# Moving the second layer's first modulation step and prenorm into the first layer's FFN, in the prompt pass of a two-layer trunk

## The chip, the cores and the metric

The kernel runs on all 8 cores of one Trainium2 chip. No core talks to another: each has its own four prompt sequences and its own quarter of a sample sequence, and the weights are read by all. The metric is the device time in microseconds (us) of the slowest core. The profile is of one execution, taken on the slowest core (core 0); its engines are TensorE (PE, with its weight loads as PEld), VectorE (DVE), ScalarE (ACT), GpSimd (POOL) and SyncE (SP).

## What is computed

Two transformer layers are run twice with one set of weights: once over a context ("prompt") of 32 sequences of 256 tokens, once over two "sample" sequences of 1024 tokens. Cut to what matters here, one layer is

```python
def trunk_layer(x, cond, layer, common, mix, ctx_kv):
    m = jax.nn.silu(cond) @ mod_w + mod_b                      # 6 x 1024 numbers
    sh1, sc1, g1, sh2, sc2, g2 = jnp.split(m[:, None, :], N_MOD, axis=-1)
    h = rms_norm(x, norm_g[0]) * (1 + sc1) + sh1               # prenorm
    mixed, kv = mixer(h, ...)                                  # layer 0: conv + attention, layer 1: attention
    x = x + g1 * rms_norm(mixed, norm_g[1])                    # postnorm
    h = rms_norm(x, norm_g[2]) * (1 + sc2) + sh2
    gate, up = jnp.split(h @ w_gu, 2, axis=-1)
    f = (jax.nn.silu(gate) * up) @ w_down                      # FFN, 2816 hidden
    x = x + g2 * rms_norm(f, norm_g[3])                        # postnorm
```

The modulation `m` depends on the condition alone, not on `x`. The first prenorm of a layer needs `sh1` and `sc1`, the first third of `m`.

## The kernel before

**Order of the work.** A core does: part 0 of layer 0's modulation; layer 0 of the prompt; part 0 of layer 1's modulation; layer 1 of the prompt; layer 0 and layer 1 of the sample. The prompt's 1024 tokens per core are held transposed (features on partitions) as two groups g = 0, 1 of 512 columns.

**No scheduler.** Every engine executes its instructions in the order in which the Python code emits them; waits are put in where a buffer is read or written. So an instruction that waits holds up all that stands behind it on its engine.

**Weights.** All weight pieces go through a ring of three SBUF buffers of 1 MB (`NWB = 3`, line 21), in the order of a list that `plan_layer` (L400) and `plan_layer_rest` (L430) write. `next_piece` (L382) is called when PE is about to use piece p, and lets POOL issue the loads up to piece p + 2. The load of piece p + 2 writes the buffer of piece p - 1 and waits until PE has finished with that one:

```python
        while wstate["issued"] < min(len(plan), pos + NWB - hold):
            issue_piece(wstate["issued"])
```

A gate/up piece `gu` is two loads of 512 KB, a modulation piece `mod`, a query piece `q1_0`, `q1_1` one load of 1 MB, a `dn` piece one of 704 KB (sizes as they lie in SBUF in bf16; HBM holds them in float32).

**The FFN** (`ffn`, L625): 11 `gu` pieces; for each, two hidden chunks jj, for each of these both groups g, with 8 matmuls (128x128 by 128x512) for the gate and 8 for the up half, so 64 matmuls per piece. Then 8 `dn` pieces, for each both groups, 22 matmuls. The squares of the results are summed on PE against ones (EvacStats, L557), with two statistics at the end. Then `postnorm` (L576) of group 0 and of group 1: Ln and Exp on ACT, then 8 pairs of DVE instructions that write xT.

**Modulation** (`mod_steps`, L481): part 0 has 4 pieces, each with 32 matmuls of only 2 columns; at the end three short DVE instructions make the parameters.

**Prenorm** (`prenorm`, L545), per group: 8 squares of xT on ACT, 8 matmuls against ones on PE, Ln and Exp on ACT, 8 STT instructions on DVE (L321), 8 ACT instructions that write hT. At the start of layer 1 (`prompt_layer1`, L906) both groups are done one after the other, then `q1_0` is multiplied, in the order chunk cc, then group g. The GLU part of `prompt_layer0` (L775) has the same order.

Of the kernel before, what the change touches and what calls it, by code (L numbers as in the profile page):

```python
# [178 lines left out]
def build_program(stop_at=None):  # L179
# [55 lines left out]
    def sb(name, shape, dt):  # L235
        return stack.enter_context(nc.sbuf_tensor("s_" + name, list(shape), dt))

    xT = sb("xT", [128, 8, 2, 512], F32)
# [36 lines left out]
    xTb = [[Buf("xT%d_%d" % (c, g)) for g in range(2)] for c in range(8)]  # L275
# [96 lines left out]
    def add_piece(tag, parts):  # L372
        plan.append((tag, parts))
# [8 lines left out]
    def next_piece(tag, hold=0):  # L382
        pos = wstate["pos"]
        while wstate["issued"] < min(len(plan), pos + NWB - hold):
            issue_piece(wstate["issued"])
            wstate["issued"] += 1
        ptag, parts = plan[pos]
        assert ptag == tag, (ptag, tag)
        wstate["pos"] += 1
        return pos % NWB  # L390

    def wsrc(w_ap, c0, n):
        return w_ap[:, c0:c0 + n].rearrange("(c p) n -> p c n", p=128)

    def plan_mod(l, part):
        p0, p1 = (0, 4) if part == 0 else (4, 12)
        for i in range(p0, p1):
            add_piece("mod%d_%d" % (l, i), [(8, 512, 0, 512, wsrc(modw_d[l], i * 512, 512))])

    def plan_layer(kind, l, with_mod=False):  # L400
        if with_mod:
            plan_mod(l, 0)
        plan_layer_in(kind, l)
        if with_mod:
            plan_mod(l, 1)
        plan_layer_rest(kind, l)

    def plan_layer_in(kind, l):
        if l == 0:
# [17 lines left out]
            add_piece("k1", parts)  # L427
            add_piece("v1", [(8, 256, 0, 256, wsrc(wqkv_d, 1280, 256))])

    def plan_layer_rest(kind, l):  # L430
        for i in range(2):
            add_piece("out%d_%d" % (l, i), [(8, 512, 0, 512, wsrc(wout_d[l], i * 512, 512))])
        for i in range(11):
            add_piece("gu%d_%d" % (l, i), [(8, 512, 0, 256, wsrc(wgu_d[l], i * 256, 256)),
                                           (8, 512, 256, 256, wsrc(wgu_d[l], FF + i * 256, 256))])
        for c in range(8):
            add_piece("dn%d_%d" % (l, c), [(JC, 128, 0, 128,
                                            wdn_d[l][:, c * 128:(c + 1) * 128].rearrange("(j p) n -> p j n", p=128))])

    sample_first = bool(os.environ.get("MK_SAMPLE_FIRST"))  # L440
    if sample_first:
        plan_layer("sample", 0, True)
        plan_layer("sample", 1, True)
        plan_layer("prompt", 0)
        plan_layer("prompt", 1)
    else:
        plan_layer("prompt", 0, True)
        plan_layer("prompt", 1, True)
        plan_layer("sample", 0)
        plan_layer("sample", 1)  # L450

# [25 lines left out]
    def do_mod(l, part, bk=None):  # L477
        for _ in mod_steps(l, part, bk):
            pass
# [65 lines left out]
    def prenorm(l, ci, nA, nB, src_t, src_b, s0, W, d0):  # L545
        srcs = [(flat(src_t, c)[:, s0:s0 + W], colbufs(src_b, c, s0, s0 + W)) for c in range(8)]
        bk = sumsq(srcs, W)
        warm(NWARM[0])
        r = rstd_from(bk.ap[:, 0:W], bk.buf, W, 1024.0, EPS)
        for c in range(8):  # L550
            t = tmp_ring()
            STT(t.ap[:, 0:W], srcs[c][0], par(l, nA, c, ci), r.ap[:, 0:W], ALU.mult, ALU.mult,
                srcs[c][1] + [r.buf, parbuf(l, nA)], [t.buf])
            ACT(flat(hT, c)[:, d0:d0 + W], t.ap[:, 0:W], AF.Identity, [t.buf, parbuf(l, nB)], colbufs(hTb, c, d0, d0 + W),
                bias=par(l, nB, c, ci))
# [20 lines left out]
    def postnorm(l, ci, nG, g, m0, W, x0, eps, stat=None):  # L576
        srcs = [(M[:, c, g, m0:m0 + W], [Mb[c][g]]) for c in range(8)]
        bk = stat if stat is not None else sumsq(srcs, W)
        warm(NWARM[1])
        r = rstd_from(bk.ap[:, 0:W], bk.buf, W, 1024.0, eps)  # L580
        for c in range(8):
            t = tmp_ring()
            STT(t.ap[:, 0:W], srcs[c][0], par(l, nG, c, ci), r.ap[:, 0:W], ALU.mult, ALU.mult,
                [Mb[c][g], r.buf, parbuf(l, nG)], [t.buf])
            TT(xT[:, c, g, x0:x0 + W], xT[:, c, g, x0:x0 + W], t.ap[:, 0:W], ALU.add, [t.buf, xTb[c][g]], [xTb[c][g]])
# [36 lines left out]
        set_rr(range(8))  # L622
        return es

    def ffn(l, ci, groups, xoff):  # L625
        for i in range(11):
            bi = next_piece("gu%d_%d" % (l, i))
            v = wview(bi, 8, 512)
            for jj in range(2):
                j = i * 2 + jj  # L630
                for (g, W) in groups:
                    bg = nb()
                    items = [(v[:, k, jj * 128:(jj + 1) * 128], hT[:, k, g, 0:W], [wbb[bi], hTb[k][g]]) for k in range(8)]
                    mm_group(bg.ap[:, 0:W], bg.buf, items)
                    bu = nb()
                    items = [(v[:, k, 256 + jj * 128:256 + (jj + 1) * 128], hT[:, k, g, 0:W], [wbb[bi], hTb[k][g]]) for k in range(8)]
                    mm_group(bu.ap[:, 0:W], bu.buf, items)
                    t = tmp_ring()
                    ACT(t.ap[:, 0:W], bg.ap[:, 0:W], AF.Silu, [bg.buf], [t.buf])
                    hv = big[:, j * 1024 + g * 512: j * 1024 + g * 512 + W]  # L640
                    TT(hv, t.ap[:, 0:W], bu.ap[:, 0:W], ALU.mult, [t.buf, bu.buf], [hidb[j][g]])
        set_rr(range(6))
        es = EvacStats([g for (g, W) in groups], [bank(6), bank(7)])
        for c in range(8):
            bi = next_piece("dn%d_%d" % (l, c))
            v = wview(bi, JC, 128)
            for (g, W) in groups:
                bk = nb()
                items = [(v[:, j, :], big[:, j * 1024 + g * 512: j * 1024 + g * 512 + W], [wbb[bi], hidb[j][g]]) for j in range(JC)]
                mm_group(bk.ap[:, 0:W], bk.buf, items)  # L650
                ACT(M[:, c, g, 0:W], bk.ap[:, 0:W], AF.Copy, [bk.buf], [Mb[c][g]])
                es.add(bk, c, g, W)
        es.flush()
        set_rr(range(8))
        for (g, W) in groups:
            postnorm(l, ci, 5, g, 0, W, xoff, EPS, stat=es.bank[g])

    def exp_recip_mul(dst_ap, dst_bufs, v_ap, v_bufs, W):
        t = tmp_ring()
# [112 lines left out]

    ybuf = [Buf("yout%d" % i) for i in range(3)]

    def prompt_layer0(mid=None):  # L775
        ci = 0
        l = 0
        for g in range(2):
# [4 lines left out]
        for i in range(2):  # L783
            bi = next_piece("glu%d" % i)
            v = wview(bi, 8, 512)
            for cc in range(2):
                c = i * 2 + cc
                for g in range(2):
                    ba = nb()
                    mm_group(ba.ap[:, :], ba.buf, [(v[:, k, cc * 128:(cc + 1) * 128], hT[:, k, g, :], [wbb[bi], hTb[k][g]]) for k in range(8)])  # L790
                    bg = nb()
                    mm_group(bg.ap[:, :], bg.buf, [(v[:, k, 256 + cc * 128:256 + (cc + 1) * 128], hT[:, k, g, :], [wbb[bi], hTb[k][g]]) for k in range(8)])
                    glu(ba, bg, 512, [(zb_v[:, c, 2 * g:2 * g + 2, 15:271], 0, 512, [zbuf_b[c]], 2)])
# [3 lines left out]
        for c in range(4):  # L797
            for g in range(2):
                bk = nb()
# [5 lines left out]
        for c in range(4):  # L805
            for g in range(2):
                bk = nb()
# [8 lines left out]
        for tl in range(8):  # L816
            g, t0_ = tl // 4, (tl % 4) * 128
            bk = nb()
# [82 lines left out]
        ckpt("p0_out")  # L901
        handoff(mixbufs, allhid)
        ckpt("p0_norm2")
        ffn(l, ci, [(0, 512), (1, 512)], 0)

    def prompt_layer1(mid=None):  # L906
        ci = 0
        l = 1
        for g in range(2):
            prenorm(l, ci, 1, 0, xT, xTb, g * 512, 512, g * 512)  # L910
        handoff(allhid, mixbufs)
        for i in range(2):
            bi = next_piece("q1_%d" % i)
            v = wview(bi, 8, 512)
            for cc in range(4):
                c = i * 4 + cc
                for g in range(2):
                    bk = nb()
                    mm_group(bk.ap[:, :], bk.buf, [(v[:, k, cc * 128:(cc + 1) * 128], hT[:, k, g, :], [wbb[bi], hTb[k][g]]) for k in range(8)])
                    ACT(q1_v[:, c, g * 512:(g + 1) * 512], bk.ap[:, :], AF.Copy, [bk.buf], [qb[c]])  # L920
        bi = next_piece("k1")
        v = wview(bi, 8, 512)
        for kv in range(4):
            for g in range(2):
                bk = nb()
# [7 lines left out]
        for tl in range(8):  # L933
            g, t0_ = tl // 4, (tl % 4) * 128
            bk = nb()
# [301 lines left out]
    try:  # L1237
# [12 lines left out]
                  writes=[xTb[c][g] for c in range(8)])  # L1250
        do_mod(0, 0)
        ckpt("mod0")
        prompt_layer0(mid=lambda bk: mod_steps(0, 1, bk))
        ckpt("p0")
        do_mod(1, 0)
        prompt_layer1(mid=lambda bk: mod_steps(1, 1, bk))
        ckpt("p1")
        load_xsa(0)
        store_y([(0, 0, 512, 0)])
# [172 lines left out]
```

How the kernel before makes its waits and increments, by code:

```python
    def replay(self, en, e):  # L131
        eng = self.eng[en]
        for waits, fn, inc, sem in eng.ops:
            for s, v in waits:
                e.wait_ge(s.h, v)
            ins = fn(e)
            if inc:
                ins.then_inc(sem.h, inc)
# [1152 lines left out]
        @block.sync  # L1291
        def _(e):
            eng = S.eng["sp"]
            for waits, fn, inc, sem in eng.ops:
                for s, v in waits:
                    e.wait_ge(s.h, v)
                if fn is None:
                    continue
                ins = fn(e)
                if inc:
                    ins.then_inc(sem.h, inc)
```

## Time and profile before

| what | value |
|---|---|
| time, median of 2 runs | 1838.8 us (1838.67 to 1838.93) |
| time of the profiled execution | 1837.76 us |
| its span, slowest core (core 0) | 1836.2 us, so 1.6 us lie around it |
| spans of the 8 cores | 1819.5 to 1836.2 us |
| PE busy | 1392.4 us, 76% of the span |
| ACT, DVE, POOL busy | 37%, 27%, 10% |
| granted TensorE clock, mean of the span | 0.850 of full |

The span is the time from the first to the last instruction on a core. Busy time is a sum over a whole engine; it does not say whether another engine waited. The granted clock (PEclk) is the share of full speed that TensorE got: 1.00 is 2.4 GHz, 0.50 is 1.2 GHz. A window row gives its length and the busy times of PE, PEld, DVE, ACT and POOL with their instructions. A timeline row gives the start, the duration, the instruction, how many of it, and in brackets the idle time before it with what ended it. The stages of the prompt pass that matter below are, in us from the start of the span: GLU of layer 0 at 73 to 106, FFN of layer 0 at 391 to 625, the passage from layer 0 to layer 1 at 625 to 665, the query pieces at 664 to 698, FFN of layer 1 from 908.

### The profile page before, as it was taken

The page shows a single profiled execution, that of the slowest core. Times are in us where ns is not written, and L with a number is a line of the kernel's source. Part 1 is how long each engine was busy: PE and PEld are TensorE (multiplying, and loading weights), DVE is VectorE, ACT ScalarE, POOL GpSimd, SP SyncE. Part 2 cuts the span into 40 slices and gives each one's busy share as a digit, 9 for nine tenths or more (in the row PEclk, how much of TensorE's full clock was granted, in tenths as well). Part 3 has the DMA queues.
Part 4 walks back from the last instruction along what each step waited for, and adds up shares of the span by engine and source line. Part 5 has one row for each costly group of instructions (what it writes and reads, how often), then busy time and mean ns, then how long its engine had stood idle before and what let it go on. Part 6 is the DMA issues. An engine that isn't in the chain of part 4 may idle for free.

```text
span 1836.2 us, 21159 instructions; the slowest of 8 cores (1819.5 to 1836.2 us)
## 1 busy us (share of the span) xinstructions
PE 1392.4 (76%) x7222; PEld 658.9 (36%) x7312; DVE 502.3 (27%) x854; ACT 687.0 (37%) x1235; POOL 190.5 (10%) x210
## 2 busy tenths in 40 slices
PE   0596873679999666997699999279785699586655
PEld 0244660224444323443244444033221244254443
DVE  0312334341110241224422100643213410352211
ACT  1423347541112252775511112543446411455211
POOL 1000000011111110000011111000000122300121
PEclk9898885789999878557799999589887799799787
DMA  9756460046557876443355676845000399951999
GB/s 193 89 93 130 77 90 4 1 56 82 69 60 74 109 75 114 70 76 46 47 69 69 71 70 83 242 87 69 1 1 1 48 149 128 112 81 26 105 137 111
DMA packets 273191, 147.52 MB, mean 80 GB/s; under 512 B 115776, under 2 KB 262720, under 8 KB 273088
## 3 DMA queue, kind: packets, MB, share of 16 engines
q0 software_dynamic: 256992, 122.11, 54.9%
q1 hardware_dynamic: 16096, 24.07, 4.1%
q8 instruction: 61, 1.00, 0.2%
q14 instruction: 42, 0.34, 0.1%
HBM read 256.73 MB, written 11.53 MB: 146 GB/s over the span
## 4 chain that ended last, share of the span: by engine, by line
PE 65%; DMA 12%; ACT 10%; DVE 8%; issue 4%; SPq 0%; ACTq 0%; DVEq 0%; POOL 0%; another core or an unknown queue 0%; POOLq 0%
PE ps L331 65%; DVE s_tmp L321 3%; DMA s_wb<-w_gu 3%; ACT s_hT L307 3%; DMA s_wb<-w_down 3%; ACT s_tmp L307 2%; DVE s_xT L311 2%; ACT s_sqr L307 2%; DMA s_wb<-modw 2%; DVE s_tmp L311 1%; DMA v<-s_stg 1%; ACT s_rstd L307 1%; DMA s_M<-xsa 1%; DMA s_ropeEs<-ropeEs 1%; DMA k0T<-s_stg 1%
## 5 line engine op out<-in xcount | busy, mean ns | idle before, releaser
L331 PE MATMUL ps<-s_hT,s_wb 128*128 128x512 bf16 (+2 forms) x3209 | 697.0, 374 | 59.1 <-DMA s_wb<-w_gu 26.4
L331 PEld LDWEIGHTS ps<-s_hT,s_wb 128*128 128x128 bf16 x3264 | 324.5, 101 | 421.2 <-issue 113.6
L307 ACT ACTIVATE s_tmp<-ps 128x512 f32<-128x512 f32 (+1 forms) x211 | 118.1, 562 | 470.6 <-PE ps L331 454.9
L331 PE MATMUL ps<-s_sqr,s_ones 128*128 128x512 bf16 (+2 forms) x233 | 104.3, 470 | 195.7 <-ACT s_sqr L307 194.0
L331 PE MATMUL ps<-s_big,s_wb 128*128 128x512 bf16 (+1 forms) x1038 | 222.7, 370 | 19.2 <-DMA s_wb<-w_down 17.5
L311 DVE TENSOR_TENSOR s_big<-s_tmp,ps 128x512 bf16<-128x512 f32 (+1 forms) x132 | 84.8, 643 | 366.5 <-PE ps L331 366.5
L321 DVE SCALAR_TENSOR_TENSOR s_tmp<-s_M,s_mpar,s_rstd 128x512 f32<-128x512 f32 (+1 forms) x112 | 78.1, 707 | 374.4 <-ACT s_rstd L307 374.4
L119 POOL DMA_DIRECT2D s_wb<-w_gu x88 | 77.0, 880 | 765.6 <-PE ps L331 764.7
L307 ACT ACTIVATE s_pbig<-ps 128x512 bf16<-128x512 f32 x224 | 124.8, 596 | 80.4 <-PE ps L331 79.4
L331 PEld LDWEIGHTS ps<-s_big,s_wb 128*128 128x128 bf16 x1056 | 105.7, 101 | 130.5 <-issue 23.9
L307 ACT ACTIVATE s_M<-ps 128x512 f32<-128x512 f32 (+1 forms) x96 | 53.9, 561 | 244.8 <-PE ps L331 244.7
L331 PE MATMUL ps<-s_big,s_diag 128*128 128x256 bf16 (+1 forms) x617 | 109.8, 327 | 31.3 <-DVE s_diag L311 31.0
L331 PEld LDWEIGHTS ps<-s_sqr,s_ones 128*128 128x128 bf16 x240 | 24.5, 103 | 262.6 <-issue 254.3
L331 PE MATMUL ps<-s_big 64*128 64x256 bf16 (+1 forms) x368 | 92.3, 355 | 32.1 <-ACT s_stg L307 31.4
L331 PE MATMUL ps<-s_pbig,s_big 128*128 128x256 bf16 (+1 forms) x364 | 93.4, 351 | 15.1 <-DVE s_hT L311 14.5
L331 PE MATMUL ps<-s_pbig,s_ones 128*128 128x256 bf16 (+1 forms) x368 | 96.3, 356 | 0.3 <-issue 0.2
L307 ACT ACTIVATE s_sqr<-s_xT 128x512 bf16<-128x512 f32 (+2 forms) x104 | 56.3, 576 | 91.6 <-PE ps L331 44.2
L331 PEld LDWEIGHTS ps<-s_big,s_diag 128*128 128x128 bf16 x620 | 59.2, 105 | 62.3 <-issue 51.5
L307 ACT ACTIVATE s_hT<-s_tmp,s_mpar 128x512 bf16<-128x512 f32 (+2 forms) x120 | 74.9, 679 | 17.5 <-DVE s_tmp L321 17.5
L321 DVE SCALAR_TENSOR_TENSOR s_tmp<-s_xT,s_mpar,s_rstd 128x512 f32<-128x512 f32 (+2 forms) x104 | 64.0, 687 | 60.5 <-ACT s_rstd L307 60.3
L331 PE MATMUL ps<-s_sc,s_wb 128*128 128x2 bf16 x768 | 23.3, 164 | 68.1 <-DMA s_wb<-modw 45.3
L119 POOL DMA_DIRECT2D s_wb<-w_down x32 | 43.0, 1344 | 237.7 <-PE ps L331 221.3
(71 smaller groups left out, 835.2 us busy)
## 6 DMA issues: line engine op xcount, KB each, us to landing
s_wb<-w_gu POOLq DMA_DIRECT2D x88, 512.0 KB, 7.9
s_wb<-modw POOLq DMA_DIRECT2D x24, 1024.0 KB, 9.4
s_wb<-w_down POOLq DMA_DIRECT2D x32, 704.0 KB, 7.8
s_wb<-w_out POOLq DMA_DIRECT2D x8, 1024.0 KB, 8.8
s_wb<-w_in POOLq DMA_DIRECT2D x6, 1024.0 KB, 9.4
s_xT<-xp SPq DMA_DIRECT2D x2, 2048.0 KB, 31.3
s_wb<-w_in POOLq DMA_DIRECT2D x8, 512.0 KB, 12.6
s_wb<-w_qkv POOLq DMA_DIRECT2D x4, 1024.0 KB, 17.1
```

What stands on the lines that cost most here:

```text
L119: eng.ops.append((waits, (lambda e, o=out_ap, i=in_ap: e.dma_start(out=o, in_=i)), 16, tb.dsem))
L307: S.op("act", lambda e, o=out, i=in_, f=func, s=scale, b=bias: e.activation(out=o, in_=i, func=f, bias=b, scale=s), reads, writes)
L311: S.op("dve", lambda e, o=out, a=a, b=b, op=op: e.tensor_tensor(o, a, b, op), reads, writes)
L321: S.op("dve", lambda e, o=out, a=a, sc=scalar, b=b, op0=op0, op1=op1: e.scalar_tensor_tensor(o, a, sc, b, op0, op1), reads, writes)
L331: S.op("pe", lambda e, o=out, l=lhsT, r=rhs, st=start, sp=stop: e.matmul(o, l, r, start=st, stop=sp), reads, writes, inc=True)
```

## The change

Three things are done, all in the prompt pass.

1. Part 0 of layer 1's modulation (4 `mod` pieces, 128 small matmuls, 3 DVE instructions) is emitted inside layer 0's FFN, between the `gu` pieces 5 and 6 (`mid_hook`), and its 4 pieces stand at that place in the list of loads.
2. Layer 1's prenorm of a group is emitted right after layer 0's last postnorm of the same group (`after_group`): postnorm 0, prenorm 0, postnorm 1, prenorm 1, where it was postnorm 0, postnorm 1, modulation, prenorm 0, prenorm 1.
3. In the `gu` pieces of every FFN, in the GLU pieces of layer 0 and in the query pieces of layer 1, the loop over the groups is put outside the loop over the chunks: each piece is first used for all of group 0, then for all of group 1. (With one group, as in the sample pass, the order stays.)

```diff
-    def plan_layer_rest(kind, l):
+    def plan_layer_rest(kind, l, next_mod=None):
         for i in range(2):
             add_piece("out%d_%d" % (l, i), [(8, 512, 0, 512, wsrc(wout_d[l], i * 512, 512))])
         for i in range(11):
+            if i == 6 and next_mod is not None:
+                plan_mod(next_mod, 0)
             add_piece("gu%d_%d" % (l, i), [(8, 512, 0, 256, wsrc(wgu_d[l], i * 256, 256)),
...
-        plan_layer("prompt", 0, True)
-        plan_layer("prompt", 1, True)
+        plan_layer("prompt", 0, True, next_mod=1)
+        plan_layer("prompt", 1, True, first_mod=False)
...
-    def ffn(l, ci, groups, xoff):
+    def ffn(l, ci, groups, xoff, mid_hook=None, after_group=None):
         for i in range(11):
+            if i == 6 and mid_hook is not None:
+                mid_hook()
             bi = next_piece("gu%d_%d" % (l, i))
             v = wview(bi, 8, 512)
-            for jj in range(2):
-                j = i * 2 + jj
-                for (g, W) in groups:
+            for (g, W) in groups:
+                for jj in range(2):
+                    j = i * 2 + jj
                     bg = nb()
...
         for (g, W) in groups:
             postnorm(l, ci, 5, g, 0, W, xoff, EPS, stat=es.bank[g])
+            if after_group is not None:
+                after_group(g)
...
-            for cc in range(2):
-                c = i * 2 + cc
-                for g in range(2):
+            for g in range(2):
+                for cc in range(2):
+                    c = i * 2 + cc
...
-        ffn(l, ci, [(0, 512), (1, 512)], 0)
-
-    def prompt_layer1(mid=None):
+        if fuse_next:
+            ffn(l, ci, [(0, 512), (1, 512)], 0, mid_hook=lambda: do_mod(1, 0),
+                after_group=lambda g: prenorm(1, ci, 1, 0, xT, xTb, g * 512, 512, g * 512))
+        else:
+            ffn(l, ci, [(0, 512), (1, 512)], 0)
+
+    def prompt_layer1(mid=None, skip_prenorm=False):
...
-        for g in range(2):
-            prenorm(l, ci, 1, 0, xT, xTb, g * 512, 512, g * 512)
+        if not skip_prenorm:
+            for g in range(2):
+                prenorm(l, ci, 1, 0, xT, xTb, g * 512, 512, g * 512)
         handoff(allhid, mixbufs)
...
-            for cc in range(4):
-                c = i * 4 + cc
-                for g in range(2):
+            for g in range(2):
+                for cc in range(4):
+                    c = i * 4 + cc
...
-        prompt_layer0(mid=lambda bk: mod_steps(0, 1, bk))
+        prompt_layer0(mid=lambda bk: mod_steps(0, 1, bk), fuse_next=True)
         ckpt("p0")
-        do_mod(1, 0)
-        prompt_layer1(mid=lambda bk: mod_steps(1, 1, bk))
+        prompt_layer1(mid=lambda bk: mod_steps(1, 1, bk), skip_prenorm=True)
```

On PE the 704 gate/up matmuls of layer 0's FFN (`s_hT` by `s_wb`) stood in one run; the modulation's are the rows on `s_sc`:

```order
 L331 MATMUL ps<-s_hT,s_wb 128x512 x8
 L331 MATMUL ps<-s_sqr,s_ones 128x512 x10
-L331 MATMUL ps<-s_hT,s_wb 128x512 x704
+L331 MATMUL ps<-s_hT,s_wb 128x512 x384
+L331 MATMUL ps<-s_sc,s_wb 128x2 x128
+L331 MATMUL ps<-s_hT,s_wb 128x512 x320
 L331 MATMUL ps<-s_big,s_wb 128x512 x44
```

They are now cut after six pieces (384 matmuls) by the 128 small ones; POOL's loads of the four `mod` pieces have moved to the same place, between the 12th and the 13th `gu` load.

On PE at the passage from layer 0 to layer 1, `s_big` are the last `dn` matmuls, the rows on `s_sqr` the statistics and sums of squares:

```order
 L331 MATMUL ps<-s_big,s_wb 128x512 x22
-L331 MATMUL ps<-s_sqr,s_ones 128x512 x2
-L331 MATMUL ps<-s_sc,s_wb 128x2 x128
-L331 MATMUL ps<-s_sqr,s_ones 128x512 x16
+L331 MATMUL ps<-s_sqr,s_ones 128x512 x18
 L331 MATMUL ps<-s_hT,s_wb 128x512 x192
 L331 MATMUL ps<-s_wb,s_hT 128x256 x64
```

The modulation is gone from here, and the sums of both groups (16) still stand ahead of the first query matmul.

On ACT at the same passage, each pair `s_tmp`, `s_rstd` is the Ln and Exp of one norm, `s_sqr` the squares and `s_hT` the last step of a prenorm:

```order
 L307 ACTIVATE s_tmp<-ps 128x512
 L307 ACTIVATE s_rstd<-s_tmp 128x512
-L307 ACTIVATE s_tmp<-ps 128x512
-L307 ACTIVATE s_rstd<-s_tmp 128x512
-L307 ACTIVATE s_sqr<-s_xT 128x512 x8
-L307 ACTIVATE s_tmp<-ps 128x512
-L307 ACTIVATE s_rstd<-s_tmp 128x512
-L307 ACTIVATE s_hT<-s_tmp,s_mpar 128x512 x8
+L307 ACTIVATE s_sqr<-s_xT 128x512 x8
+L307 ACTIVATE s_tmp<-ps 128x512
+L307 ACTIVATE s_rstd<-s_tmp 128x512
+L307 ACTIVATE s_hT<-s_tmp,s_mpar 128x512 x8
```

The Ln and Exp of group 1's postnorm, second before, now stand behind the whole prenorm of group 0; on DVE the eight STT of prenorm 0 stand between the two postnorms in the same way.

## Rows read from the trace of the kernel before

**Rows 1.** Window of layer 0's FFN: five busy times, PEclk, DMA share, GB/s.
```profile
399.00:625.00 226.00, 224.83 (x1026) 102.48 (x1048) 30.18 (x44) 43.66 (x75) 26.52 (x26) 1.00 0.61 73
```
**Rows 2.** Timeline of PE at the passage: start, duration, instructions, [idle before].
```profile
620.29 4.91 PE L331 MATMUL ps<-s_big,s_wb 128*128 128x512 bf16 x21
...
626.74 1.74 PE L331 MATMUL ps<-s_sc,s_wb 128*128 128x2 bf16 x64
636.69 0.99 PE L331 MATMUL ps<-s_sc,s_wb 128*128 128x2 bf16 x32 [8.21 <-DMA s_wb<-modw]
643.89 0.99 PE L331 MATMUL ps<-s_sc,s_wb 128*128 128x2 bf16 x32 [6.20 <-DMA s_wb<-modw]
...
664.27 2.15 PE L331 MATMUL ps<-s_hT,s_wb 128*128 128x512 bf16 x8
```
**Rows 3.** Timeline of ACT: norms at the passage, then the query chunks' copies.
```profile
627.70 0.60 ACT L307 ACTIVATE s_tmp<-ps 128x512 f32<-128x512 f32 x1
...
654.23 5.36 ACT L307 ACTIVATE s_hT<-s_tmp,s_mpar 128x512 bf16<-128x512 f32 x8 [4.63 <-DVE s_tmp L321]
...
677.67 0.60 ACT L307 ACTIVATE s_big<-ps 128x512 bf16<-128x512 f32 x1 [1.19 <-PE ps L331]
...
698.39 0.60 ACT L307 ACTIVATE s_big<-ps 128x512 bf16<-128x512 f32 x1 [1.19 <-PE ps L331]
```
**Rows 4.** Timeline of DVE at the passage.
```profile
629.18 0.75 DVE L321 SCALAR_TENSOR_TENSOR s_tmp<-s_M,s_mpar,s_rstd 128x512 f32<-128x512 f32 x1 [82.18 <-ACT s_rstd L307]
...
651.92 0.69 DVE L311 TENSOR_TENSOR s_xT<-s_xT,s_tmp 128x512 f32<-128x512 f32 x1
...
653.39 5.39 DVE L321 SCALAR_TENSOR_TENSOR s_tmp<-s_xT,s_mpar,s_rstd 128x512 f32<-128x512 f32 x8
```
**Rows 5.** Timeline of POOL at the passage: the issues of the loads.
```profile
625.75 0.88 POOL L119 DMA_DIRECT2D s_wb<-modw  x1 [9.05 <-PE ps L331]
628.54 0.88 POOL L119 DMA_DIRECT2D s_wb<-modw  x1 [1.92 <-PE ps L331]
629.88 0.88 POOL L119 DMA_DIRECT2D s_wb<-w_qkv  x1 [0.46 <-issue]
```
**Rows 6.** DMA issues from 625 to 660: size of one, median us from issue to landing.
```profile
s_wb<-w_qkv POOLq DMA_DIRECT2D x2, 1024.0 KB, 19.6
```
**Rows 7.** Timeline of PE in layer 1: out projection and FFN, after a norm.
```profile
868.47 5.86 PE L331 MATMUL ps<-s_hT,s_wb 128*128 128x512 bf16 x16
...
908.55 7.81 PE L331 MATMUL ps<-s_hT,s_wb 128*128 128x512 bf16 x23
```
**Rows 8.** Window in the start of layer 0's FFN (columns as in rows 1).
```profile
392.00:394.00 2.00, 2.00 (x7) 0.61 (x5) 1.28 (x2) 1.05 (x2) 0.00 (x0) 0.50 0.00 0
```
**Rows 9.** Timeline of DVE: postnorm and prenorm of group 1 ahead of layer 0's FFN.
```profile
377.88 0.75 DVE L321 SCALAR_TENSOR_TENSOR s_tmp<-s_M,s_mpar,s_rstd 128x512 f32<-128x512 f32 x1 [17.04 <-ACT s_rstd L307]
...
388.94 0.69 DVE L311 TENSOR_TENSOR s_xT<-s_xT,s_tmp 128x512 f32<-128x512 f32 x1
...
392.71 5.39 DVE L321 SCALAR_TENSOR_TENSOR s_tmp<-s_xT,s_mpar,s_rstd 128x512 f32<-128x512 f32 x8 [3.08 <-ACT s_rstd L307]
```
**Rows 10.** Timeline of PE at the start of layer 0's FFN.
```profile
390.99 7.12 PE L331 MATMUL ps<-s_hT,s_wb 128*128 128x512 bf16 x21
...
399.06 41.17 PE L331 MATMUL ps<-s_hT,s_wb 128*128 128x512 bf16 x187 [0.29 <-ACT s_hT L307]
```
**Rows 11.** Timeline of PE in the GLU of layer 0.
```profile
73.41 4.54 PE L331 MATMUL ps<-s_hT,s_wb 128*128 128x512 bf16 x18
...
81.55 18.66 PE L331 MATMUL ps<-s_hT,s_wb 128*128 128x512 bf16 x77 [0.26 <-ACT s_hT L307]
```
**Rows 12.** Timeline of ACT: the last sigmoid of that GLU.
```profile
106.04 0.60 ACT L307 ACTIVATE s_tmp<-ps 128x512 f32<-128x512 f32 x1 [2.86 <-PE ps L331]
```
**Rows 13.** Timeline of PE in the last FFN of the sample pass.
```profile
1727.81 6.25 PE L331 MATMUL ps<-s_hT,s_wb 128*128 128x256 bf16 x32 [6.82 <-DMA s_wb<-w_gu]
...
1764.26 5.12 PE L331 MATMUL ps<-s_hT,s_wb 128*128 128x256 bf16 x32 [3.58 <-DMA s_wb<-w_gu]
```

More of the change, by code:

```diff
@@ L398, in plan_mod, with plan_layer @@
             add_piece("mod%d_%d" % (l, i), [(8, 512, 0, 512, wsrc(modw_d[l], i * 512, 512))])
-    def plan_layer(kind, l, with_mod=False):
-        if with_mod:
+    def plan_layer(kind, l, with_mod=False, first_mod=True, next_mod=None):
+        if with_mod and first_mod:
             plan_mod(l, 0)
@@ L405, in plan_layer @@
             plan_mod(l, 1)
-        plan_layer_rest(kind, l)
+        plan_layer_rest(kind, l, next_mod)
     def plan_layer_in(kind, l):
@@ L773, in build_program, with prompt_layer0 @@
     ybuf = [Buf("yout%d" % i) for i in range(3)]
-    def prompt_layer0(mid=None):
+    def prompt_layer0(mid=None, fuse_next=False):
         ci = 0
```

## The prediction

> **What bounds the kernel now.** I read the timeline of each engine around the three places that the change touches. The reader is to see two unlike stretches. In layer 0's FFN PE is the bound: in the 226 us window it is busy for 224.8, at full clock, and no row shows it waiting, while the DMA engines are busy for 0.61 of the time [rows 1]. At the passage to layer 1 the bound is the chain of norms on ACT and DVE: the last `dn` matmuls end at 620.29 + 4.91 = 625.2 us [rows 2], the DVE then works without a gap from 629.18 to 652.6 on the two postnorms and goes on with prenorm 0 at 653.39 [rows 4]. The modulation lies beside this: PE waits 8.21 and 6.20 us for its third and fourth piece [rows 2], but both matmul groups are over at 644.9, before the DVE is free. So it costs next to nothing today. What follows it, the sums of prenorm 0, would save time only if the DVE could take up prenorm 0 earlier.
>
> Full-speed pace: the query copies at 677.67 and 698.39 are 12 groups of 8 matmuls apart [rows 3], so 20.72 / 96 = 0.216 us per matmul, and a `gu` piece of 64 takes 13.8.
>
> **Part 1, the modulation inside the FFN: a cost.** What is added there is 32 small matmuls four times, 0.99 us each or less [rows 2], and four loads of 1 MB. What decides is when the pieces land. The ring has three buffers, and the load of the third `mod` piece writes the buffer of `gu` piece 5, so POOL cannot issue it before PE has ended that piece. Call that moment E. The first two pieces have been issued 27.6 and 13.8 us before E and are there. The same happens today with the last `dn` piece in the place of `gu` 5, and E at 625.2: POOL issues the third piece at 625.75, the fourth at 628.54, and then the piece that comes after, today `q1_0`, at 629.88 [rows 5]. PE gets the third at 636.69, which is E + 11.5, the fourth at 643.89, E + 18.7 [rows 2], and the piece after lands 19.6 us after its issue [rows 6], at 649.5, E + 24.3. In the changed kernel that piece is `gu` 6, of the same 1 MB, and PE has nothing else to do in between. Nothing hides this: the FFN is where PE is the bound. I put the PE stall, with the 128 small matmuls in it, at 24.3 us. Bounds: not under 18.7 + 0.99 = 19.7 (`gu` 6 landing with the fourth piece), and not over 32.8, three loads that take 10.94 each (625.75 to 636.69) without overlap. `gu` 7 is issued when PE is done with the third piece, about E + 12.5, and would land some 7.3 us after `gu` 6 (in the last FFN, where loads set the pace, PE's `gu` starts at 1727.81 and 1764.26 are five pieces apart [rows 13]), long before PE ends `gu` 6; the queue then catches up.
>
> After such a gap PE starts slowly: two microseconds into layer 0's FFN, after the norms, the granted clock is 0.50 [rows 8], and after the same gap in layer 1 the first 16 matmuls take 5.86 us [rows 7] where 16 x 0.216 = 3.5 is the pace. So `gu` 6 loses 2.4 us more (between 0, if the small matmuls kept the clock up, and twice that). Part 1: 24.3 + 2.4 = 26.7 us, between 20 and 37.
>
> One rule of the Trainium skill gives another price. "DMA: Bandwidth & Descriptors", section "Bandwidth", fits a load by GpSimd as 2.0 us plus its bytes at 436 GB/s for one core alone. Counted on the 2 MB of float32 that such a piece reads, an estimate by that page is 6.8 us for the third piece and 4.8 for each behind it, so E + 17 in the place of E + 24.3. The trace disagrees, with 10.94 us for the first on eight loading cores, and I keep the rows; by the rule the result below would be 7 us lower.
>
> **Part 2, the passage: a small gain.** The norms of both groups stay on ACT and DVE, only interleaved. Built from rows: postnorm 0 starts on DVE at 629.18 as today [rows 4]. From the start of a postnorm to the start of the same group's prenorm STT it is 392.71 - 377.88 = 14.83 us where nothing else disturbs it [rows 9], so STT 0 at 644.0. From there to the last hT it is 654.23 + 5.36 - 653.39 = 6.2 [rows 3, 4], so ACT is free at 650.2. Only now come Ln and Exp of postnorm 1, which stand behind all this on ACT: 629.18 - 627.70 = 1.5 us until the DVE starts [rows 3, 4], at 651.7 (today the DVE goes on without a break). Its last sum on PE follows, and the matmuls behind it: today's FFN starts 390.99 - 377.88 = 13.1 us after its postnorm [rows 9, 10]. So the first query matmul is at 664.8, against 664.27 today [rows 2]; it cannot be earlier, as the sums of group 1 stand ahead of it on PE. hT of group 1 is complete at 651.7 + 14.8 + 6.2 = 672.7. The new loop order gives PE 32 matmuls of group 0 first: 5.86 for the first 16 [rows 7] and 16 x 0.216 make 9.3 us, to 674.1, so group 1 is no longer waited for. 96 more take 20.7: end at 694.8, against 698.4 today [rows 3]. Gain 3.6 us, between 0 (if the chain is some us longer) and 5. The query loads now come during the `dn` pieces and are in time, as the `mod` pieces are today.
>
> **Part 3, the loop order elsewhere: small gains.** It pays where PE waits for hT of group 1. Layer 0's FFN starts at 390.99, and by 399.06 22 matmuls are done [rows 10]; with 32 of group 0 in hand, 16 + (8.07 - 5.86) / 0.216 = 26 would be: 0.9 us. FFN of layer 1: 23 in 7.81 us today [rows 7], 25 then: 0.4 us. GLU: 18 in the first 4.54 us from 73.41, then 14 x 0.216 = 3.0, so 32 at 81.0, just when group 1 is there (the stream starts at 81.55 [rows 11]); 96 more give 101.7, against 106.0 today [rows 12]: 4.3 us, and not under 2.6, the 12 matmuls that would be done by 81.5 beyond today's 18 and five single ones. Nothing is added by the swap: each matmul loads its own weights in either order. Sum 5.6, between 3 and 7.
>
> **The sum.** +26.7 - 3.6 - 5.6 = +17.5 us. The profiled execution took 1837.8, 1.0 below the median of 1838.8, so 1855.3 by its own time and 1856 on the median's scale. With all bounds against each other it is 20 - 12 = +8 to 37 - 3 = +34.
>
> **Rivals.**
> A. The stall is hidden after all: the `mod` pieces and `gu` 6 are in SBUF when PE comes to them, and PE pays 4 x 0.99 = 4 us. Then 4.0 - 9.2 = -5.2, 1834 us. For it: PE's small matmuls are short, and the DMA engines idle for 0.39 of the FFN [rows 1]. Against it: an idle DMA engine does not help while the buffer is taken, and today's POOL rows show the issue only after PE's release [rows 5]. The point from which the kernel is not slower is a cost of part 1 of 9.2 us.
> B. The backlog lasts: the three loads do not overlap (stall 32.8, restart 2.4), and `gu` 7 and 8 are late too by some us each, as the small `gu` runs wait for loads in the last FFN [rows 13]. 35 - 9.2 = +26 and 5 for the second: 1870 us. For it: eight cores load at once. Against it: 13.8 us of PE work per piece against 7.3 per load.
> C. The passage gains much more, since prenorm 0 no longer waits for the modulation: if the queries of group 0 could start at 650.2, PE would finish its 32 matmuls by 659.5 and then wait for hT of group 1 until 672.7, with 96 matmuls left, 693.4. That is 1.4 us better than forecast, 1854 us; the late end is group 1's either way.
> D. After the gap the clock stays at 0.50 for the five `gu` pieces left: 5 x 13.8 = 69 us more, 1925. The rows speak against it: layer 0's FFN starts at 0.50 [rows 8] and runs at 1.00 from 399 on [rows 1].
>
> **How the numbers follow.** The forecast 0.72, A 0.07, B 0.13, C 0.06, D 0.02; C's time lies within the forecast's range. The forecast's own range is 1849 to 1864. For 8 in 10 I reach a part of the way to A and B: 1844 to 1868. Within 2% of the time before (1802 to 1876), about what a measurement of this kernel can tell from no change, lie the forecast, A and most of B: 0.95. Slower by over 2% is D and the tail of B: 0.04. Faster by over 2%, 37 us, has no mechanism here: 0.01.
>
> **What would show it.** In the profile after: PE waits of some 10, 6 and 5 us for `modw`, `modw` and `w_gu` in the middle of layer 0's FFN, its window some 27 us longer, and a clock of 0.50 at the end of the gap; no PE wait for `modw` at the passage, but from the last `dn` matmul to the first query matmul still about 39 us; on ACT the Ln of postnorm 1 after hT of group 0; query pieces and GLU without single matmuls that wait for `s_hT`. The prediction is wrong if the FFN gap is under 15 or over 35 us, or if the queries start before 655.

## The result, and the profile after

| what | before | changed |
|---|---|---|
| median of all runs | 1839.6 us (8 runs) | 1860.3 us (9 runs) |
| ratio, changed to before | | 1.0108, 95% interval 1.0095 to 1.0122 |
| spans of the cores in the profiled execution | 1819.5 to 1836.2 us | 1836.5 to 1857.2 us |

The change makes the kernel 1.1% slower, some 20 us, where 17.5 were forecast. Some executions fall into a slower state, in which one die shows a lower clock; the ratios are those of the executions outside it. The profile after is of core 6, the slowest.

The gap that the prediction put into layer 0's FFN is in the timeline of PE, after the change:

```profile
459.70 13.76 PE L331 MATMUL ps<-s_hT,s_wb 128*128 128x512 bf16 x62
473.30 1.74 PE L331 MATMUL ps<-s_sc,s_wb 128*128 128x2 bf16 x64
485.12 1.00 PE L331 MATMUL ps<-s_sc,s_wb 128*128 128x2 bf16 x32 [10.08 <-DMA s_wb<-modw]
492.17 0.99 PE L331 MATMUL ps<-s_sc,s_wb 128*128 128x2 bf16 x32 [6.05 <-DMA s_wb<-modw]
500.21 39.95 PE L331 MATMUL ps<-s_hT,s_wb 128*128 128x512 bf16 x170 [7.05 <-DMA s_wb<-w_gu]
```

`gu` piece 5 ends at E = 473.3. The first two modulation pieces are there, PE waits 10.08, 6.05 and 7.05 us for the next three, and `gu` 6 starts at 500.21, E + 26.9. The first two waits are those of [rows 2], 8.21 and 6.20, moved to a place where nothing covers them. POOL's timeline says why:

```profile
446.38 0.87 POOL L119 DMA_DIRECT2D s_wb<-modw  x1 [12.07 <-PE ps L331]
460.19 0.87 POOL L119 DMA_DIRECT2D s_wb<-modw  x1 [12.94 <-PE ps L331]
474.00 0.87 POOL L119 DMA_DIRECT2D s_wb<-modw  x1 [12.94 <-PE ps L331]
475.10 0.87 POOL L119 DMA_DIRECT2D s_wb<-modw  x1 [0.22 <-PE ps L331]
476.19 1.75 POOL L119 DMA_DIRECT2D s_wb<-w_gu  x2 [0.22 <-issue]
```

The first two loads go out 27 and 13 us ahead of E, the third at 474.00, when PE lets go of `gu` 5's buffer, and two more right behind it. This answers to [rows 5]; behind E the fourth `mod` load and the first of `gu` 6 go out 1.5 and 1.8 us sooner than their counterparts there.

Windows of the restart (length; busy us of PE, PEld, DVE, ACT, POOL; clock; DMA share; GB/s):

```profile
498.00:500.00 2.00, 0.00 (x0) 0.14 (x2) 0.00 (x0) 0.00 (x0) 0.00 (x0) 0.50 1.34 162
500.00:502.00 2.00, 1.79 (x5) 0.67 (x5) 0.00 (x0) 0.00 (x0) 0.00 (x0) 0.50 1.27 151
502.00:504.00 2.00, 2.00 (x6) 0.66 (x5) 0.00 (x0) 0.39 (x1) 0.00 (x0) 0.50 1.24 143
504.00:506.00 2.00, 2.00 (x8) 0.83 (x7) 0.00 (x0) 0.21 (x1) 0.00 (x0) 0.71 1.31 170
506.00:508.00 2.00, 2.00 (x11) 0.88 (x9) 0.69 (x1) 0.00 (x1) 0.00 (x0) 1.00 1.45 195
```

PE is busy again from 500.2 on, at half clock until about 505, with 5 to 8 matmuls per 2 us where 11 record at full clock. This is [rows 8] again.

The passage after the change, in PE's timeline, the last down-projection matmuls and the first of the queries:

```profile
646.86 4.91 PE L331 MATMUL ps<-s_big,s_wb 128*128 128x512 bf16 x22
...
691.64 43.70 PE L331 MATMUL ps<-s_hT,s_wb 128*128 128x512 bf16 x188
```

ACT's timeline there, from the table load ahead of postnorm 0 to the first key copy:

```profile
652.97 1.28 ACT L307 ACT_TABLE_LOAD   x1
...
671.44 5.36 ACT L307 ACTIVATE s_hT<-s_tmp,s_mpar 128x512 bf16<-128x512 f32 x8 [0.95 <-DVE s_tmp L321]
676.71 0.58 ACT L307 ACTIVATE s_tmp<-ps 128x512 f32<-128x512 f32 x1
...
723.62 0.60 ACT L307 ACTIVATE s_stg<-ps 128x512 f32<-128x512 f32 x1 [1.13 <-PE ps L331]
```

And the DVE's, the STT of prenorm 0, the start of postnorm 1, the STT of prenorm 1:

```profile
670.60 5.39 DVE L321 SCALAR_TENSOR_TENSOR s_tmp<-s_xT,s_mpar,s_rstd 128x512 f32<-128x512 f32 x8 [3.08 <-ACT s_rstd L307]
678.53 0.75 DVE L321 SCALAR_TENSOR_TENSOR s_tmp<-s_M,s_mpar,s_rstd 128x512 f32<-128x512 f32 x1 [2.54 <-ACT s_rstd L307]
...
693.36 4.73 DVE L321 SCALAR_TENSOR_TENSOR s_tmp<-s_xT,s_mpar,s_rstd 128x512 f32<-128x512 f32 x7 [3.08 <-ACT s_rstd L307]
```

From the last down-projection matmul (651.8) to the first query matmul it is 39.9 us, against 39.1 before [rows 2]. The Ln of postnorm 1 (676.71) stands behind hT of group 0, and the DVE, which worked without a break before [rows 4], now idles 3.08, 2.54 and 3.08 us. What is gained comes later: the 188 recorded query and key matmuls run as one row, with no single ones that wait for `s_hT`.

**Two measures for what follows**, each worked out from rows of ACT and PE on all 8 cores. *FFN window*: from ACT's table load at the first Silu of layer 0's FFN to the next table load (the Ln of postnorm 0). *Passage*: from that table load to the first copy of a key chunk into `s_stg`, one chunk after the last query matmul (here 723.62 - 652.97 = 70.65). Before, the FFN window is 227.5 us on every core and the passage 73.7.

| kernel | FFN window, mean | passage, mean |
|---|---|---|
| before | 227.5 | 73.7 |
| changed | 254.8 (250.2 to 257.7) | 70.5 |
| loop order alone | 226.4 | 68.3 |
| changed, old loop order | 255.3 | 74.5 |
| changed, pieces spread | 229.6 | 70.5 |
| changed, four loads left out | 232.8 | 70.6 |
| changed, dummy matmuls in the gap | 252.6 | 70.1 |
| loop order, sums first | 226.4 | 64.1 |
| pieces spread, old order of norms | 229.6 | 66.5 |

### The profile page after: what moved, and what is told of

Same layout as the page of the kernel before. It is cut to its first block, busy times and chain, and to the rows that moved or that the text cites. A ratio compares the mean times of both kernels' runs of the same rounds, so it can differ in the third digit from the quotient of the medians.

```text
span 1857.2 us, 21166 instructions; the slowest of 8 cores (1836.5 to 1857.2 us)
## 1 busy us (share of the span) xinstructions
PE 1386.3 (75%) x7223; PEld 657.6 (35%) x7312; DVE 502.6 (27%) x854; ACT 687.6 (37%) x1235; POOL 190.1 (10%) x210
## 4 chain that ended last, share of the span: by engine, by line
PE 65%; DMA 13%; ACT 9%; DVE 8%; issue 4%; SPq 0%; ACTq 0%; DVEq 0%; POOL 0%; another core or an unknown queue 0%; POOLq 0%
PE ps L331 65%; DMA s_wb<-w_gu 4%; DMA s_wb<-w_down 3%; DVE s_tmp L321 3%; DVE s_xT L311 3%; ACT s_tmp L307 2%; ACT s_hT L307 2%; ACT s_sqr L307 2%; DMA s_wb<-modw 2%; DVE s_tmp L311 1%; DMA v<-s_stg 1%; ACT s_rstd L307 1%; DMA k0T<-s_stg 1%; DMA s_ropeEs<-ropeEs 1%; DMA s_M<-xsa 1%
```

## The experiments

**The loop order alone.** The kernel before, with the three loops swapped:

```diff
-            for jj in range(2):
-                j = i * 2 + jj
-                for (g, W) in groups:
+            for (g, W) in groups:
+                for jj in range(2):
+                    j = i * 2 + jj
```

> The kernel before with only the new loop order (group outside chunk) in the GLU, gate/up and query pieces; the modulation and the norms stay at the passage. Theory (the loop order is what gains, the modulation was hidden at the passage): layer 0's FFN window, from its first Silu table load to the next table load, 1 us shorter than the 227.5 of before, from that table load to the one of layer 1's FFN 3 to 4 us shorter than 289.5 (mean over the cores), GLU to attention 3 us shorter; 8 to 9 us in all, 1830 to 1832. Rival (moving the modulation is what shortens the passage, the loops are worth nothing): 1838 to 1840.

Measured: ratio 0.9959, interval 0.9935 to 0.9983; FFN window 1.1 us shorter, GLU to attention (from ACT's table load at the GLU to the next one) 3.4 in the mean over the cores, passage 5.4. The rival falls: this third of the change gains by itself, without the other two.

**Without the loop order.** The changed kernel with the swaps undone.

> The changed kernel with the old loop order: only the modulation in the FFN and the interleaved norms. Theory: the FFN window 27 to 28 us longer than before, the passage not shorter (group 1's hT is complete at about the same time after the last down-projection matmul, 47 us), 1866 to 1868. Rival (interleaved norms without the modulation shorten the passage by themselves): passage 3 us shorter, 1861 to 1863.

Measured: ratio 1.0169 (1.0152 to 1.0186), FFN window 27.8 us longer than before, passage 74.5. So the interleaved norms without the modulation between them do not shorten the passage, they lengthen it by 0.8 us, and the rival falls. The median, 1871.8 us, lies 4 us above the expected range.

**The pieces spread over the FFN.** Same loads, same matmuls, other places:

```diff
-            if i == 6 and next_mod is not None:
-                plan_mod(next_mod, 0)
+            if i in (2, 4, 6, 8) and next_mod is not None:
+                m = i // 2 - 1
+                add_piece("mod%d_%d" % (next_mod, m), [(8, 512, 0, 512, wsrc(modw_d[next_mod], m * 512, 512))])
...
+            set_rr(range(7))
+            mh = mid_hook(bank(7))
...
-            if i == 6 and mid_hook is not None:
-                mid_hook()
+            if i in (2, 4, 6, 8) and mh is not None:
+                next(mh, None)
```

> The changed kernel with the four modulation pieces spread: one after each of gate/up pieces 1, 3, 5 and 7, in the list of loads too, in a PSUM bank of its own. The loads and matmuls are the same in number. Theory (what costs is that the ring of three lets only two of five consecutive pieces be loaded ahead): PE waits for no load in the FFN, each piece costs its 1 us of small matmuls; FFN window 230 to 232, total 1835 to 1838. Rival (the four extra loads cost their 7.3 us each wherever they stand, for the DMA engines are short): FFN window about 255, total 1858 to 1862.

Measured: FFN window 229.6, ratio 0.9977 (0.9965 to 0.9989). In PE's timeline, of this kernel, the modulation costs its own 0.8 us each time (445.30 to 446.10) and no wait for `modw` is left:

```profile
417.68 27.79 PE L331 MATMUL ps<-s_hT,s_wb 128*128 128x512 bf16 x128
445.30 0.94 PE L331 MATMUL ps<-s_sc,s_wb 128*128 128x2 bf16 x32
446.10 27.79 PE L331 MATMUL ps<-s_hT,s_wb 128*128 128x512 bf16 x128
```

The DMA engines had room for the four loads; what they lacked was a free buffer in time. The rival (7.3 us per load wherever it stands), which asks for a window of about 255, is out by 25 us.

**The loads left out.**

```diff
-            if i == 6 and next_mod is not None:
-                plan_mod(next_mod, 0)
...
-            bi = next_piece("mod%d_%d" % (l, i))
+            bi = fixed if fixed is not None else next_piece("mod%d_%d" % (l, i))
```

> The changed kernel without the four loads of layer 1's first modulation part: its 128 small matmuls stand at the same place in the FFN and multiply with gate/up piece 5, which is still in its buffer (that third of the modulation is so left out of the computation). Theory: the wait is all loads; FFN window 230 to 231, total 1835 to 1837. Rival (the small matmuls, or the break they make in the gate/up stream, cost it): FFN window over 240, total over 1845.

Measured: FFN window 232.8, the same on every core to within 0.1; the profiled execution took 1839.4 us, 2.4 above the expected range. The wait is gone, so it was all loads. But the window is 2 us over the expected 231, and PE's rows show why. First this kernel's timeline of PE behind `gu` 5 and at the start of the down projection:

```profile
473.51 3.66 PE L331 MATMUL ps<-s_sc,s_wb 128*128 128x2 bf16 x128
477.37 23.00 PE L331 MATMUL ps<-s_hT,s_wb 128*128 128x512 bf16 x97 [0.20 <-issue]
...
549.01 7.28 PE L331 MATMUL ps<-s_big,s_wb 128*128 128x512 bf16 x32 [0.94 <-DVE s_big L311]
```

Then its windows behind `gu` 5 (columns as above):

```profile
475.00:477.00 2.00, 2.00 (x74) 2.00 (x71) 0.00 (x0) 0.00 (x0) 0.00 (x0) 1.00 0.00 0
477.00:479.00 2.00, 1.80 (x12) 0.90 (x11) 0.53 (x3) 0.00 (x0) 0.41 (x1) 0.77 0.00 0
479.00:481.00 2.00, 2.00 (x7) 0.66 (x5) 0.00 (x0) 0.60 (x1) 1.34 (x2) 0.50 0.00 0
481.00:483.00 2.00, 2.00 (x10) 0.90 (x9) 0.44 (x1) 0.00 (x0) 0.00 (x0) 0.88 0.78 84
```

The clock falls to 0.50 behind 3.66 us of two-column matmuls, with a pause of 0.2 us only before `gu` 6. The second reason is the wait of 0.94 us. The FFN takes the 8 PSUM banks in turn (`nb`) for its 88 gate and up results, and the down projection always starts with bank 0. By this count the last of the 88 lies in bank 7, but in bank 0 when the modulation has taken one bank out of turn, and then PE must wait until the DVE has read it. The wait of 0.94 us stands on all 8 cores of the three kernels with the count moved by one (changed, old loop order, loads left out) and on no core of the others.

The window less the small matmuls is 229.1, against 226.4 with the loop order alone. Of these 2.7 us, 0.9 is that wait, and 1.8 is left for the clock.

**Dummy matmuls in the gap.**

```diff
+        if fill is not None:
+            warm(fill[4])
...
             bi = next_piece("mod%d_%d" % (l, i))
             v = wview(bi, 8, 512)
+            if fill is not None:
+                warm(fill[i])
```

with `fill` = 0, 0, 42, 24, 28.

> The changed kernel with dummy matmuls (ones by a mask, 128x512, into a bank that nobody reads) put into the three waits inside the FFN: 42 ahead of the third modulation piece, 24 ahead of the fourth, 28 behind it, 20.3 us of them at 0.216 us each. Theory (the half clock after the gap costs 2.4 us on top of the loads): the granted clock stays at 1.00 through the gap, gate/up piece 6 starts when it did, FFN window 2 to 3 us shorter than the changed kernel's 254.8 (mean over the cores, which scatter from 250 to 258), so the window minus the gap before gate/up piece 6 is 226 to 227 instead of 229. Rival (the slow start is no matter of the clock, or the dummies delay the pieces): that difference stays at 229 or the gap grows.

Measured (one run, 1864.8 us), in the timeline of PE of this kernel's slowest core (`s_mask1t` by `s_ones` are the dummies):

```profile
475.82 9.23 PE L331 MATMUL ps<-s_mask1t,s_ones 128*128 128x512 bf16 x42
486.60 0.94 PE L331 MATMUL ps<-s_sc,s_wb 128*128 128x2 bf16 x32 [1.55 <-DMA s_wb<-modw]
...
495.65 7.89 PE L331 MATMUL ps<-s_mask1t,s_ones 128*128 128x512 bf16 x28
503.38 8.80 PE L331 MATMUL ps<-s_hT,s_wb 128*128 128x512 bf16 x40
```

Two windows of the same core, in the gap and behind it:

```profile
484.00:494.00 10.00, 7.19 (x61) 3.38 (x59) 0.00 (x0) 0.00 (x0) 0.87 (x1) 1.00 1.14 149
...
500.00:504.00 4.00, 4.00 (x20) 1.77 (x19) 0.00 (x0) 0.00 (x0) 0.00 (x0) 1.00 1.27 152
```

`gu` 6 starts at full clock (from 494 to 500 the mean is 0.72 on this core, so the clock was down for a part of that stretch, and up again in time). From the first small matmul to `gu` 6 the gap is 23.5 to 29.2 us, mean 26.2, against 20.4 to 28.9, mean 25.0, in the changed kernel: 1.2 us more. In part the rival is right here: on four cores, this one among them, both loads of `gu` 6 had landed 1.5 to 2.3 us before the last 28 dummies were done, so these held it up, and PE's row at 503.38 shows no wait for a load. The window less the gap is 226.4 on every core, against 228.8 to 230.2, mean 229.8. Not all of these 3.4 us are the clock's. At the start of the down projection the changed kernel has the wait for bank 0, here in PE's timeline of core 6:

```profile
572.62 5.55 PE L331 MATMUL ps<-s_big,s_wb 128*128 128x512 bf16 x25 [0.94 <-DVE s_big L311]
```

The kernel with the dummies has not, since their three runs take three banks more. Its row on its slowest core:

```profile
572.45 7.93 PE L331 MATMUL ps<-s_big,s_wb 128*128 128x512 bf16 x36
```

So the half clock cost 3.4 - 0.9 = 2.4 us (3.35 - 0.94 before rounding), and dummies give that back; the loads they can't hasten.

**Sums first.** The kernel before with the loop order, and in `prompt_layer1`:

```diff
-        for g in range(2):
-            prenorm(l, ci, 1, 0, xT, xTb, g * 512, 512, g * 512)
+        prenorm_pair(l, ci, 1, 0, xT, xTb)
...
+    def prenorm_pair(l, ci, nA, nB, src_t, src_b):
...
+        for g in range(2):
...
+            bk = sumsq(srcs, 512)
+            rs.append(rstd_from(bk.ap[:, :], bk.buf, 512, 1024.0, EPS))
...
+        for g in range(2):
+            for c in range(8):
...
+                STT(t.ap[:, :], ss[g][c][0], par(l, nA, c, ci), rs[g].ap[:, :], ALU.mult, ALU.mult,
...
+                ACT(hT[:, c, g, :], t.ap[:, :], AF.Identity, [t.buf, parbuf(l, nB)], [hTb[c][g]],
```

> The kernel before with the new loop order, and at the passage the prenorms of layer 1 reordered another way: sums of squares and Ln, Exp of both groups first, then the STT and hT steps of group 0, then of group 1. The modulation stays at the passage. Theory (what bounds the passage is the idle time of the DVE between the STT of group 0 and of group 1, 7.3 us before): that idle time is gone, the queries start about 3 to 4 us earlier than in the kernel with the loop order alone and do not wait for group 1; from the table load of layer 0's last postnorm to that of layer 1's FFN 6 to 8 us shorter than 289.5, total 1826 to 1829. Rival (PE or the loads of the query pieces bound the start): no shorter than with the loop order alone, 1830 to 1832.

Measured: ratio 0.9920 (0.9894 to 0.9945), the lowest of all; passage 64.1, 9.6 us under before. The stretch between the two table loads is 9.1 us shorter than 289.5, more than expected; the median of 1831.9 lies over the expected range, on a chip on which the kernel before took 1847.3. The DVE's timeline at the passage in the kernel with the loop order alone (core 0):

```profile
644.00 5.39 DVE L321 SCALAR_TENSOR_TENSOR s_tmp<-s_xT,s_mpar,s_rstd 128x512 f32<-128x512 f32 x8
656.68 5.39 DVE L321 SCALAR_TENSOR_TENSOR s_tmp<-s_xT,s_mpar,s_rstd 128x512 f32<-128x512 f32 x8 [7.29 <-ACT s_rstd L307]
```

And in this one (core 0):

```profile
649.36 10.69 DVE L321 SCALAR_TENSOR_TENSOR s_tmp<-s_xT,s_mpar,s_rstd 128x512 f32<-128x512 f32 x16
```

The 7.29 us of idle DVE between the two groups is gone: 16 STT in one run. On core 2 the first query matmul comes 30.9 us after the table load (652.99 - 622.12), 7.0 earlier than with the loop order alone (652.26 - 614.39 = 37.9), twice what was expected (7.5 in the mean over the cores). The passage gains only 4.2 of it. PE's timeline at the first query matmuls, and ACT's at the hT that they read (core 2):

```profile
652.99 9.34 PE L331 MATMUL ps<-s_hT,s_wb 128*128 128x512 bf16 x20 [2.17 <-ACT s_hT L307]
```

```profile
652.14 9.89 ACT L307 ACTIVATE s_hT<-s_tmp,s_mpar 128x512 bf16<-128x512 f32 x16
```

The queries now run up against ACT: the first eight matmuls come about 0.61 us apart, as ACT writes hT (9.89 / 16 = 0.62), where the pace is 0.216, some 3 us in all. The ten behind them run at half clock (the granted clock is 0.50 from 653 to 661), some 2 us. This is a version that beats both kernels, and it leaves the modulation at the passage.

**Pieces spread, norms in the old order.** The spread kernel without `after_group`; `prompt_layer1` does both prenorms behind both postnorms.

> The kernel with the spread modulation pieces and the new loop order, but layer 1's prenorms back behind both postnorms, as before the change. Theory (interleaving the norms lengthens the passage by about 2 us, since postnorm 1 stands behind prenorm 0 on ACT and DVE): from the table load of layer 0's last postnorm to that of layer 1's FFN 4 to 5 us shorter than 289.5, against 2.3 with interleaving; total 1833 to 1836. Rival (the interleaving is what gains at the passage): 0 to 1 us shorter, 1837 to 1839.

Measured: passage 66.5, against 70.5 with interleaving; ratio 0.9948 (0.9930 to 0.9966). The stretch named in the expectation is 5.4 us shorter (2.3 with interleaving), a little more than expected; the median, 1838.4 us, lies 2.4 over the expected range, on the chip on which the kernel before took 1847.3. So interleaving costs 4.0 us. Not quite half of it is the chain itself: the first query matmul comes 691.64 - 652.97 = 38.7 us after the table load in the changed kernel, and 658.39 - 621.54 = 36.9 here. Timelines of ACT and of PE, of this kernel (core 2):

```profile
621.54 1.28 ACT L307 ACT_TABLE_LOAD   x1
...
658.39 13.97 PE L331 MATMUL ps<-s_hT,s_wb 128*128 128x512 bf16 x64
```

The clock differs too. Windows at the start of the queries, of the changed kernel:

```profile
684.00:691.00 7.00, 2.20 (x4) 0.42 (x4) 5.87 (x9) 3.03 (x5) 0.00 (x0) 0.50 0.00 0
691.00:693.00 2.00, 1.74 (x5) 0.73 (x6) 0.00 (x0) 1.09 (x3) 0.00 (x0) 0.50 0.00 0
693.00:695.00 2.00, 2.00 (x6) 0.66 (x5) 1.64 (x3) 1.05 (x3) 0.00 (x0) 0.50 0.00 0
```

Of this kernel:

```profile
654.00:658.00 4.00, 3.46 (x7) 0.73 (x7) 0.00 (x0) 4.00 (x8) 0.00 (x0) 0.53 0.00 0
658.00:660.00 2.00, 1.91 (x10) 0.97 (x10) 0.00 (x0) 1.26 (x3) 0.00 (x0) 1.00 0.00 0
```

When interleaved, the sums of group 1 follow the DVE one by one, PE is busy for 2.2 of 7 us, and the queries start at half clock; in the old order the eight sums run in one go (3.46 of 4 us), and the queries start at full clock. That the sums run in one go is not enough, though. With the loop order alone they do so too, and the queries (from 654.88 on) still start at half clock. PE's timeline and windows of that kernel (core 0):

```profile
650.87 4.22 PE L331 MATMUL ps<-s_sqr,s_ones 128*128 128x512 bf16 x8 [15.12 <-ACT s_sqr L307]
...
653.00:655.00 2.00, 2.00 (x6) 0.55 (x6) 0.00 (x0) 1.36 (x3) 0.00 (x0) 0.50 0.00 0
655.00:657.00 2.00, 2.00 (x8) 0.74 (x7) 0.32 (x1) 1.23 (x2) 0.00 (x0) 0.64 0.00 0
```

Why the clock comes back earlier in one of these two kernels stays open.

## Why the prediction was right, point by point

- *Part 1, the stall of 24.3 us:* the gap, from the first small matmul to `gu` 6, is 25.0 us in the mean (20.4 to 28.9 by core). The mechanism, the ring of three, is shown from both sides: spread `mod` pieces wait for nothing, and without the loads the gap is 3.7. Rival A, that the stall is hidden, is out. So is B for its larger part: it is 7.4 us in the mean (8.0 on core 6) from the fourth piece to `gu` 6, where 5.6 were taken from the rows of `q1_0`, but PE waits for no `gu` piece behind that. That the size fits to 0.7 us is partly luck. The third and fourth piece came at E + 10.8 and 17.6 in the mean, ahead of the forecast 11.5 and 18.7, and this hid most of the later `gu` 6. And 19.6 is the median of two loads: `q1_0` itself took 20.4 on the core that was read, and over the eight cores of the kernel before it lands 21.6 to 25.6 us behind E.
- *The restart of 2.4 us:* right, in kind and in size: 2.4 in the mean, once the 0.9 us for bank 0 is taken off. The prediction did not have that wait. The 16 matmuls of [rows 7] were measured behind a stretch in which PE ran a sum every 1.5 us, so the size need not have carried over. D is out, the clock is back after some 5 us.
- *The fit for loads of the Trainium skill* ("DMA: Bandwidth & Descriptors"; the fit stands in the section "Anatomy of one DMA — SWDGE (gpsimd) path", not in "Bandwidth") would have made the stall 17 us by the prediction's estimate. The measured 25.0, with eight cores loading, decides against it here.
- *Part 2, the gain of 3.6 at the passage:* 3.2. The net was right, the parts were not all seen. Three effects add up, taken one after the other: the loop order gives 5.4 (73.7 to 68.3), taking the modulation away from the passage gives 1.8 (68.3 to 66.5), and interleaving takes 4.0 back (66.5 to 70.5). The step that fails is "so it costs next to nothing today": the first query matmul comes 1.0 us earlier with the modulation away (36.9 behind the table load, 37.9 with the loop order alone), 0.8 of it because the modulation's three short DVE instructions stood between postnorm 1 and prenorm 0 (652.61 to 653.39 in [rows 4]). The other 0.8 of the 1.8 comes behind that point, where the queries start at full clock and not at half. The prediction had the longer wait on ACT and the slow first 16 matmuls of the interleaved order in its sum, so the net came out; it did not see that with the new loop order the old order of the norms would have been the better one.
- *Part 3:* FFN of layer 0, 0.9 forecast, 1.1 measured; FFN of layer 1, 0.4 and 0.9; GLU 4.3, and in the profile 3.9 from the first GLU matmul to the last sigmoid (32.5 to 28.6, mean over the cores). By the time of the attention 2.8 of it is left here, and 2.7 to 4.1 in the other kernels with the same loop: between the two stand the stores of keys and values, and that stretch alone scatters from 78 to 86 us over the cores of the kernel before.
- *The sum:* 25.0 + 3.4 - 1.1 in the FFN, -3.2 and about -0.9 and -2.8 elsewhere is +20.4. The 3.4 is 2.4 for the clock and 0.9 for bank 0. The forecast of +17.5 was short by 0.7 for the gap, 0.9 for bank 0, 1.5 for the GLU and 0.4 for the passage, and over by 0.7 in the two FFNs. Rival C, that the queries could start at 650, did not occur; its price wasn't tried.

## What to carry to other kernels

PE's waits for the modulation cost nothing where the DVE's work covered them, and their full length where PE itself was the bound: look at what covers a wait before moving it. With this ring of three buffers only two pieces are loaded ahead, so four small pieces used in quick succession stalled PE for 25 us although the DMA engines had room; one of them between every two large ones waited for nothing. The two norm chains ran best here step by step (both sums, then both scalings: passage 64.1), next one after the other (66.5 to 68.3), and worst interleaved with the postnorms (70.5). No kernel was run that has both the spread pieces and the sums first.

## What was not expected

A busy PE was not always one kept at full clock: 128 matmuls of two columns, back to back for 3.66 us, left the granted clock at 0.50 behind them, at a cost of 1.8 us, while the same 32 at a time (0.8 us between `gu` pieces) cost no clock: the spread kernel's window is 226.4 + 4 x 0.8 = 229.6, which is what was measured. And at the passage the eight sums of group 1 were followed by queries at full clock in one kernel only, the one with the old order of norms and the modulation away; where they came one by one the queries started at half clock, and with the loop order alone, where they ran in one go, too.

A change in one place also moved a wait into another: one PSUM bank taken out of turn in the middle of the FFN cost 0.9 us some 70 us later, at the first matmul of the down projection.
